# Weight chunks in transfers of four instead of two, in the middle of both expert layers

**Trace summary.** One profiled execution on the slowest core, in us unless ns is written; L12 is line 12 of the kernel. 1 busy time (PEld: TensorE's weight loads), 2 busy tenths in 40 slices (PEclk: granted clock), 3 DMA queues, 4 the chain that ended last, 5 costly groups with the idle time before them and its releaser, 6 DMA issues.

```text
span 582.6 us, 9409 instructions
## 1 busy us (share of the span) xinstructions
PE 536.5 (92%) x3980; PEld 337.7 (58%) x3980; DVE 186.2 (32%) x315; ACT 179.0 (31%) x339; POOL 19.4 (3%) x38
## 2 busy tenths in 40 slices
PE   8999999999999997787899999999999999995776
PEld 6878787555545544252588878875555455451423
DVE  4897845311101101010474476453111011010102
ACT  5655825111011111010484797351110111110101
POOL 1017000000000000000000000000000000000000
PEclk9999999999999999897999999999999999999979
DMA  8999999999999999999999995698999999999995
GB/s 285 426 428 417 422 420 419 401 425 430 426 422 430 424 427 427 426 428 415 425 422 427 419 391 202 261 422 343 427 429 429 426 425 427 427 425 426 428 416 213
DMA packets 24530, 234.66 MB, mean 403 GB/s; under 512 B 2720, under 2 KB 3872, under 8 KB 6176
## 3 DMA queue, kind: packets, MB, share of 16 engines
q1 hardware_dynamic: 23824, 231.83, 95.5%
q0 software_dynamic: 656, 2.14, 0.9%
HBM read 232.91 MB, written 1.05 MB: 402 GB/s over the span
## 4 chain that ended last, share of the span: by engine, by line
PE 66%; DMA 25%; ACT 4%; DVE 3%; issue 2%; SPq 1%; another core or an unknown queue 0%; ACTq 0%
DMA raw<-stream 25%; PE psum L1433 15%; PE psum L1412 7%; PE psum L1489 7%; PE psum L332 7%; PE psum L333 7%; PE psum L334 7%; PE psum L1461 7%; PE psum L1504 1%; PE psum L638 1%; ACT whi L315 1%; PE psum L1470 1%; ACT hid L1574 1%; PE psum L1253 1%; DVE pb L668 1%
## 5 line engine op out<-in xcount | busy, mean ns | idle before, releaser
L1433 PE MATMUL psum<-raw,x 128*32 128x512 f32 x688 | 91.1, 638 | 24.5 <-issue 12.3
L324 DVE TENSOR_TENSOR raw_lo<-raw,whi 128x1024 fp32r<-128x1024 f32 (+1 forms) x54 | 64.1, 1209 | 31.4 <-ACT whi L315 31.3
L1489 PE MATMUL psum<-y,pickT 128*128 128x256 f32 x256 | 69.5, 404 | 0.0
L1412 PEld LDWEIGHTS psum<-pick,h 128*128 128x128 f32 x512 | 59.0, 193 | 17.1 <-issue 14.8
L1384 DVE TENSOR_TENSOR pick<-pick,lists 128x256 f32<-128x256 f32 x16 | 6.8, 425 | 181.1 <-PE psum L1504 181.1
L1489 PEld LDWEIGHTS psum<-y,pickT 128*128 128x128 f32 x256 | 45.6, 194 | 31.9 <-issue 27.5
L1412 PE MATMUL psum<-pick,h 128*128 128x128 f32 x512 | 62.8, 280 | 1.0 <-DVE pick L1376 1.0
L315 ACT CAST whi<-raw 128x1024 fp32r<-128x1024 f32 (+1 forms) x54 | 53.5, 1015 | 29.4 <-PE psum L334 25.0
L332 PE MATMUL psum<-whi,hnT_hi 128*128 128x512 f32 x144 | 57.3, 398 | 1.7 <-DVE raw_lo L324 1.7
L333 PE MATMUL psum<-whi,hnT_lo 128*128 128x512 f32 x144 | 57.0, 396 | 0.0
L1433 PEld LDWEIGHTS psum<-raw,x 128*32 128x32 f32 x688 | 20.0, 113 | 63.7 <-issue 52.8
(11 more groups left out here) (226 smaller groups left out, 518.4 us busy)
## 6 DMA issues: line engine op xcount, KB each, us to landing
raw<-stream SPq DMA_DIRECT2D x55, 2048.0 KB, 34.5
raw<-stream SPq DMA_DIRECT2D x47, 1024.0 KB, 13.3
late<-stream SPq DMA_DIRECT2D x17, 2048.0 KB, 31.8
late<-stream SPq DMA_DIRECT2D x22, 1024.0 KB, 13.0
raw<-stream SPq DMA_DIRECT2D x4, 512.0 KB, 20.7
late_alone<-stream SPq DMA_DIRECT2D x2, 1024.0 KB, 9.8
xT<-x_turned SPq DMA_DIRECT2D x4, 256.0 KB, 6.0
raw<-stream SPq DMA_DIRECT2D x4, 256.0 KB, 5.4
```

The lines of the kernel that those rows point to most:

```text
L324: nc.vector.tensor_tensor(raw_lo[PLACE[c].place][:, cols], chunk(c)[:, cols], whi[:, n % SPLIT, cols].bitcast(F32), ALU.subtract).then_inc ...
L1412: mm = nc.tensor.matmul(psum[:, b, (k - ks[0]) * P:(k - ks[0] + 1) * P], h[:, t, k * P:(k + 1) * P], pick[:, t, :], start=(t == 0), stop=( ...
L1433: nc.tensor.matmul(psum[rows, b, :], lhs[:, rows], chunk(c)[:, e * W4:(e + 1) * W4], start=start, stop=stop).then_inc(moe_used, 1)
L1489: nc.tensor.matmul(psum[:, 4 + i, t * QUARTER:(t + 1) * QUARTER], pickT[:, t * P:(t + 1) * P], y[:, i % 2, :], start=(q == 0 and t == 0), ...
```

**Old kernel.**

| what | value |
|---|---|
| time, median of 3 runs | 582.98 us (582.52 to 584.12) |
| span of the profiled execution | 582.6 us |
| TensorE busy | 536.5 us (92%) |
| VectorE, ScalarE busy | 186.2 us, 179.0 us |
| moved by the transfer engines | 234.66 MB in 24530 packets, mean 403 GB/s |
| transfers of two chunks, 2048 KB | 55 to raw places, 17 to late ones; median 34.5 and 31.8 us from issue to landing |
| transfers of one chunk, 1024 KB | 47 to raw places, 22 and 2 to late ones; 13.3, 13.0 and 9.8 us |

**Reference program.**

```python
for layer in range(DEPTH):
    ...
    h = h + jnp.einsum('bse,ed->bsd', mixed, w_out_even[i])      # or the odd mixer
    h = h + hierarchical_moe(rms_norm(h, ffn_norm[layer]), ...)
...
def hierarchical_moe(x, w_rg, w_re, w_gate, w_up, w_down):
    ...                                    # one group of 4, then 2 of its 8 experts for each token
    for g in range(N_GROUPS):
        hid = jax.nn.silu(jnp.einsum('nd,edf->nef', xt, w_gate[g])) * \
            jnp.einsum('nd,edf->nef', xt, w_up[g])
        hid = hid * combine[:, g, :, None].astype(hid.dtype)
        out = out + jnp.einsum('nef,efd->nd', hid, w_down[g],
                               preferred_element_type=jnp.float32)
```

**Patch.** Chunks 60 to 99 and 170 to 209, which came in pairs, come in fours: one transfer with 32 KB for each partition, into four neighbouring places, which raises one semaphore when all of it is there. These are quads 4 to 6 of each expert layer and the first four chunks of quad 7. The other chunks come alone or in pairs as before. The stream lies in memory in blocks of four chunks instead of two, with two empty chunks ahead of the experts of layer 1. The skipped code's loads are rewritten to fit.

```diff
+FOURS = tuple(tuple(range(p, p + 4)) for p in itertools.chain(range(0, RAW, 4), range(RAW + 1, PLACES, 4)))
+
 ALONE = frozenset(itertools.chain(range(0, 4), range(16, 46), range(104, 110), range(126, 156), range(214, CHUNKS)))
+IN_FOURS = frozenset(itertools.chain(range(60, 100), range(170, 210)))
+def in_stream(c):
+    return c if c < MOE1 else c + 2
...
-        together = (c,) if c in ALONE else (c, c + 1)
+        together = (c,) if c in ALONE else tuple(range(c, c + 4)) if c in IN_FOURS else (c, c + 1)
+        assert in_stream(c) % len(together) == 0
...
-        fitting = [(p,) for p in open_to] if len(chunks) == 1 else [d for d in DOUBLES if set(d) <= set(open_to)]
+        groups = {1: [(p,) for p in open_to], 2: DOUBLES, 4: FOURS}[len(chunks)]
+        fitting = [g for g in groups if set(g) <= set(open_to)]
...
-        raw = [fixed(f"raw{i}", [P, 2, CH]) for i in range(RAW // 2)]
+        raw = [fixed(f"raw{i}", [P, 4, CH]) for i in range(RAW // 4)]
...
-            return stream[c // 2, :, c % 2, :]
+        def from_stream(c, n):
+            return stream[in_stream(c) // 4, :, in_stream(c) % 4:in_stream(c) % 4 + n, :]
...
-                sp.dma_start(two_places(PLACE[c].place)[:], stream[c // 2]).then_inc(landed[PLACE[c].told_by], 16)
+                sp.dma_start(places_from(PLACE[c].place, len(chunks)), from_stream(c, len(chunks))
+                             ).then_inc(landed[PLACE[c].told_by], 16)
...
-        "stream": np.ascontiguousarray(stream.reshape(CHUNKS // 2, 2, P, CH).transpose(0, 2, 1, 3)),
+        "stream": np.ascontiguousarray(stream.reshape(-1, 4, P, CH).transpose(0, 2, 1, 3)),
```

More of the change, by code:

```diff
@@ L209, in hybrid_kernel @@
         late_alone = at("late_alone", [P, CH], 10)
-        late = [at(f"late{n}", [P, 2, CH], kib) for n, kib in enumerate(range(18, 82, 16))]
+        late = [at(f"late{n}", [P, 4, CH], kib) for n, kib in enumerate(range(18, 82, 32))]
         whi = at("whi", [P, SPLIT, CH], 50, F32R)
@@ L234, in hybrid_kernel, with places_from @@
         moe_used = sem("moe_used")
-        def two_places(place):
-            return raw[place // 2] if place < RAW else late[(place - RAW - 1) // 2]
+        def places_from(place, n):
+            four, nth = (raw[place // 4], place % 4) if place < RAW else (late[(place - RAW - 1) // 4], (place - RAW - 1) % 4)
+            return four[:, nth:nth + n, :]
         def chunk(c):
             place = PLACE[c].place
[L241 to L245, removed]
-            return stream[c // 2, :, c % 2, :]
+            return late_alone[:] if place == RAW else places_from(place, 1)[:, 0, :]
+        def from_stream(c, n):
+            return stream[in_stream(c) // 4, :, in_stream(c) % 4:in_stream(c) % 4 + n, :]
         def chunk_landed(eng, c):
@@ L264, in load_piece @@
             arrival = piece_landed[c, first] if (c, first) in APART else landed[PLACE[c].told_by]
-            sp.dma_start(chunk(c)[:, cols], from_stream(c)[:, cols]).then_inc(arrival, 16)
+            sp.dma_start(chunk(c)[:, cols], from_stream(c, 1)[:, 0, cols]).then_inc(arrival, 16)
         def load_chunks(sp, chunks):
@@ L275, in load_chunks @@
             elif len(chunks) == 1:
-                sp.dma_start(chunk(c), from_stream(c)).then_inc(landed[PLACE[c].told_by], 16)
+                sp.dma_start(chunk(c), from_stream(c, 1)[:, 0, :]).then_inc(landed[PLACE[c].told_by], 16)
             else:
-                sp.dma_start(two_places(PLACE[c].place)[:], stream[c // 2]).then_inc(landed[PLACE[c].told_by], 16)
+                sp.dma_start(places_from(PLACE[c].place, len(chunks)), from_stream(c, len(chunks))
+                             ).then_inc(landed[PLACE[c].told_by], 16)
         def late_free(sp, layer, n):
@@ L1630, in spill_sp @@
                     cols = slice((n % EACH) * W4, (n % EACH + 1) * W4)
[L1631 to L1634, removed]
+                    first = in_stream(c) // 4
+                    sp.dma_start(spill_gu[:, 0:4, :], stream[first, :, :, cols]).then_inc(spl.landed, 16)
+                    sp.dma_start(spill_gu[:, 4:KD, :], stream[first + 1, :, :, cols]).then_inc(spl.landed, 16)
+                    sp.dma_start(spill_down[:], stream[first + 2, :, :, cols]).then_inc(spl.landed, 16)
                 sp.wait_ge(spl.y_done, ALL)
@@ L1655, in spill_pe @@
                 for n in range(ALL):
-                    pe.wait_ge(spl.landed, 64 * (n + 1))
+                    pe.wait_ge(spl.landed, 48 * (n + 1))
                     if n:
@@ L1804, in tiles @@
         return w.reshape(2, 4, P, n, W4).transpose(3, 0, 2, 1, 4).reshape(n, 2, P, CH)
-    stream = np.empty((CHUNKS, P, CH), np.float32)
+    stream = np.zeros((-(-in_stream(CHUNKS) // 4) * 4, P, CH), np.float32)
     def mixer(c0, w_in, order, names, w_out, out_order):
@@ L1819, in laid_out @@
     for layer, c0 in enumerate((MOE0, MOE1)):
-        moe = stream[c0:c0 + MOE_CHUNKS].reshape(QUADS, PER_QUAD, P, EACH, W4)
+        moe = stream[in_stream(c0):in_stream(c0) + MOE_CHUNKS].reshape(QUADS, PER_QUAD, P, EACH, W4)
         up = moe[:, :GU_CHUNKS].reshape(QUADS, GU_CHUNKS, P, EACH, 2, FF)
```

**Effect.** Run time stayed within half a per cent, up by 0.32%.

| | before | after |
|---|---|---|
| time, median of 9 runs each | 583.03 us (582.52 to 584.34) | 584.56 us (582.73 to 587.53) |
| ratio after to before | | 1.0032, 95% interval 1.0016 to 1.0047 |

The change makes the kernel slower by 0.32%, 1.5 us by the medians. One thing is to be kept in mind when the two profiles are laid side by side: their spans are 582.6 and 582.8 us, nearly the same. In all runs of both kernels whose span is known the time is 1.7 to 1.8 us more than the span of the core. So the profile of before shows one of its longest runs (about 584.3 us), and that of after shows the run of 584.56 us, the median. The two traces alone therefore hide the difference, and stretches of them are compared instead.

A forecast was written before the change was run, and what follows sets the result against it. The prediction took the weight stream to bound the kernel where the change acts. About +2 us in each layer, less some of the 0.9 us from faster transfers, gave about +2.5 us: 585.5 us, 8 times in 10 between 581.5 and 590.

The forecast's parts named there:

- slower: Case for the whole kernel: the change makes it slower by more than 0.3%; chance 0.53.
- within 0.3%: Case for the whole kernel: its time stays within 0.3% of before; chance 0.27.
- faster: Case for the whole kernel: the change makes it faster by more than 0.3%; chance 0.2.
- Transfers bound the stretch, and larger packets raise the rate a little: Where fours come, the weight stream limits; 427 rises to about 431 GB/s, 0.9 us less in each layer.
- Places and issue don't bind: In the stream's queue, places are no limit: it holds far more than one transfer of four; no cost given.
- The coarse arrival: In the quad before a layer's last, TensorE must wait for whole fours and is 1.5 to 2.5 us late.
- The clock: Behind quad 6's wait the clock falls too: 3.38 us for 16 matmuls against 1.92, counted in the lateness.
- Branch ahead of the last quad: The jump over spill code, idle 5.89 to 6.40 us, comes after the late work and moves with it.
- Nearly all of the lateness reaches the end: The last chunk waited only 0.36 us, so nearly all lateness reaches each layer's end, about +2 us.
- The sum, +2.5 us: Whole kernel: about +2 us in each layer, less some of the 0.9 us, about +2.5 us in all.
- The strongest way to the other side: Rate up 2%, both layers' arrivals 2 us earlier, coarse waits covered, end at about 580.5 us; no own chance given.

**Why the prediction was right, and where a term was off.**

The main cause, as the runs show it: a transfer of four chunks raises its semaphore once, when all four have landed, and near the end of each expert layer TensorE has used up its lead and stands waiting for exactly these chunks. With the transfers left at two chunks and only the waits made to cover four, the kernel took 587.05 us (1.0051 of before, interval 1.0031 to 1.0070); with the same memory layout, places and issue but a wait for each pair it took 582.80 us (0.9994, interval 0.9982 to 1.0005). That the larger packets give a part of this back is likely (fours in quads 4 and 5 alone made the kernel faster, 581.21 us), but the difference between 1.0051 and the 1.0032 of the whole change is not clear of noise. What the whole change leaves is 584.56 us against 583.03.

Of the three cases that the prediction named, slower, within 0.3% and faster, slower came true by a hair: the ratio is 1.0032, and its interval reaches from 1.0016 to 1.0047, across that border.

Point by point:

- **Transfers bound the stretch, and larger packets raise the rate a little: right.** The prediction took the difference between single chunks (419 GB/s) and pairs (427) for a fixed cost of each packet and estimated 431 GB/s for fours. The stretch from 125 to 195 us, fours in its last half, went from 427 to 432 GB/s. In quad 6, where TensorE wakes at the landings, four chunks follow each other by 9.71 to 9.73 us in fours, which is 431 to 432 GB/s, and in layer 0 by 9.78 to 9.79 in pairs that are told together. That is 0.07 us for a four, or 0.7 us over the ten fours of a layer, and 0.9 us was forecast. The 20.6 us that TensorE needs for a quad (a group of four experts, 12 chunks), against about 29.5 us for its arrival, are not in the rows that the prediction cites but stand in the same trace: quad 4 of layer 0 starts at 187.18 us and quad 5 at 207.79. The Trainium skill, in the page "DMA: Bandwidth & Descriptors", section "Where 436 GB/s comes from", puts the ceiling of the ports through which the transfer engines write at 435.2 GB/s. The 431 to 432 measured here fit below it, so by that figure, an estimate, under 1% would be left for still larger packets.
- **Places and issue don't bind: right.** With the new memory layout and four places claimed at once, but a semaphore for each pair as before, the time did not change (0.9994).
- **The coarse arrival delays TensorE by 1.5 to 2.5 us in quad 6, the last but one of a layer: right in kind, at the upper end or above it in size.** Laid beside the kernel that knows each pair by itself, the changed kernel lost 2.59 us in layer 0 and 2.07 us in layer 1 from the start of quad 5 to the first work behind the branch, the jump over the skipped code ahead of the last quad (in layer 1 from 499.21 to 557.44 us, against 498.13 to 554.29), with the gain in rate already in these figures. As forecast, it is the down chunks that come late: in layer 1 TensorE waits 1.58 us for their four, where the other kernel has them in time. The pair that ended a wait of 3.79 us in the trace of before, from which the prediction started, was itself late in that run (6.21 us behind the pair before it, 536.77 after 530.56; with pairs told apart 4.81, 535.38 after 530.57). The clock, which the prediction counted in, is the smaller part. In layer 0 the first wait of quad 6 is 3.66 us instead of 1.78, and 16 matmuls behind it take 3.51 us instead of 1.92: the clock has fallen toward the lower of its two levels (1.2 and 2.4 GHz; 0.79 granted in the mean over 8 us, against 1.00). But the next wait, 1.75 us, takes these 1.59 us up, and about half a microsecond of the clock's cost is left at the down chunks. The Trainium skill says in "TensorE: Matmul & The Clock Gate", section "HAM oscillation — how this bites in real kernels", that a wait for a transfer between two bursts can make the second start throttled, and this trace agrees. It isn't so behind every such wait: with two transfers of two chunks behind one semaphore, a wait of 3.74 us in layer 1 was followed by 16 matmuls in 1.92 us.
- **Branch ahead of the last quad: right.** It costs 5.93 us in layer 1, 5.89 before, and moved with the work. The first four of the last quad, which lies behind it, was not waited for: in layer 1 it had landed 1.8 us before TensorE was through the branch.
- **Nearly all of the lateness reaches the end: by these traces too large a step.** In the same pair of traces 1.87 of the 2.59 us are left at the last down chunk of layer 0 (from quad 5's start 206.81 to 286.95, against 207.60 to 285.87), but only 0.79 of the 2.07 us at that of layer 1 (499.21 to 576.55, against 498.13 to 574.68). The kernel that is in time at the branch does not keep its lead in the last quad: in layer 1 it waits there again, 0.42 us for the last pair of gate and up chunks and 0.43 and 0.32 us for two single down chunks, so transfers set its end, and the late one loses less than it was behind. The prediction read that slack from the one wait of 0.36 us in a run that was among the slowest of the kernel before. What is left passes through the odd mixer whole, as forecast: 1.08 us behind at the end of layer 0 (286.95 against 285.87) and at quad 5 of layer 1 (499.21 against 498.13).
- **The sum, +2.5 us: larger than the +1.5 us of the medians, and near it in part by luck.** The lateness at the branch came out larger than forecast and the share of it that reaches the end smaller, and the two errors work against each other. The two runs differ by 1.86 us (584.56 and 582.70), 1.08 of it from layer 0 and 0.79 from layer 1. How much of the missing microsecond each step explains stays open, since single runs scatter by as much: the changed kernel was 0.79 us ahead already at the start of quad 4 of layer 0 (186.20 against 186.99), and the last pair ahead of its first four had landed 1.78 us earlier than in the other kernel (163.86 against 165.64).
- **The strongest way to the other side, that the rate covers the waits: it fails for the whole change and holds for a part of it.** With fours in quads 4 and 5 alone, where TensorE still works from its lead, the kernel took 581.21 us, 0.9961 of before (0.9947 to 0.9976). With fours in quad 6 and at the start of quad 7 alone it took 586.13 us, 1.0041 (1.0026 to 1.0057). The two halves of the change have opposite signs. The 580.5 us that the prediction gave for this way were not worked out: 2 us in each of two layers would make 579.

What stays open: the half with fours in quads 4 and 5 gained more than its expected 1.1 us. Its trace can't tell why. The last pair of gate and up chunks of quad 6 comes 1.53 us earlier in layer 0 than in the kernel whose pairs were told apart (243.24 against 244.77), but the pair ahead of the first four had landed 1.62 us earlier already (164.02 against 165.64), so none of it can be put down to the fours. Nor was it tried how far the wide spread of the slower kernels (583.67 to 589.81 us with the late fours alone, against 582.52 to 584.34 before) comes from the clock, and how far from single landings that are late.

**What to carry to other kernels.**

A larger transfer is two things at once: cheaper bytes and a coarser signal. Where the reader still works from a lead, only the first counts (581.21 us with fours there alone, against 583.46); where it waits for each arrival, the second outweighs it (586.13 us with fours there alone). A slower clock behind the longer wait can add to that. So make transfers large while the reader lags and small before the point where it catches up, and find that point in the timeline (the first wait that a landing ends), not in the mean share of busy time.

**What the runs showed of the hardware.**

The rate is not yet flat at 16 KB packets: 419 GB/s over a stretch of nearly all 8 KB for each partition, 427 with 16 KB, and 431 to 432 with 32 KB (four chunks of 1 MB in 9.71 to 9.73 us). And a wait that grew by 1.88 us (1.78 to 3.66) came with 1.59 us more in the 16 matmuls behind it, at a lower granted clock. Such a cost is not simply added to the time: here the next wait, of 1.75 us, took it up, and elsewhere a wait of 3.74 us was followed by 16 matmuls at the full clock (1.92 us).
